# Attention run as 32 blocks over four score banks, and the output projection cut into two halves, in a hybrid encoder

**Trace summary.** How to read it: one execution, slowest core, us unless ns; L and a number is a source line. 1 busy time by engine, 2 the same in 40 slices (tenths; PEclk the granted TensorE clock), 3 DMA queues, 4 the chain that set the end, 5 groups by cost and what they waited for, 6 DMA issues and landing times.

```text
span 3432.5 us, 55792 instructions
## 1 busy us (share of the span) xinstructions
PE 3042.6 (89%) x21176; PEld 2289.2 (67%) x21176; DVE 1132.7 (33%) x1904; ACT 1114.4 (32%) x1661; POOL 1347.8 (39%) x844
## 2 busy tenths in 40 slices
PE   5976789999997778999999668999999967889997
PEld 3742668887783266887777237688787724768875
DVE  3567430001357651000136754100014674410001
ACT  3443223223344322233244332322324432233322
POOL 3410435554440044555534013455453302355543
PEclk8997889999998788999999879999999987999999
DMA  3330212232232111223224021222232402122223
GB/s 108 100 74 23 54 50 89 95 96 84 86 105 49 37 40 60 93 98 94 87 85 115 21 47 37 74 98 93 85 98 81 117 1 51 51 74 98 98 85 99
DMA packets 211847, 259.87 MB, mean 76 GB/s; under 512 B 142848, under 2 KB 151040, under 8 KB 211136
## 3 DMA queue, kind: packets, MB, share of 16 engines
q1 hardware_dynamic: 210608, 255.01, 24.6%
q10 hardware_dynamic: 1040, 2.10, 0.2%
HBM read 229.67 MB, written 27.39 MB: 75 GB/s over the span
## 4 chain that ended last, share of the span: by engine, by line
PE 34%; issue 34%; POOL 18%; DVE 12%; POOLq 1%; ACT 1%; DMA 1%; DVEq 0%; SPq 0%; ACTq 0%
POOL Wlo L879 13%; PE bank L1396 5%; PE bank L1397 5%; PE bank L1398 5%; PE bank L1604 4%; POOL A_lo L884 3%; PE bank L1575 3%; DVE stat L1159 2%; DVE prod L1198 1%; DVE XS L1201 1%; PE bank L1591 1%; PE bank L1651 1%; PE bank L1679 1%; PE bank L1698 1%; PE bank L1666 1%
## 5 line engine op out<-in xcount | busy, mean ns | idle before, releaser
L879 POOL TENSOR_TENSOR Wlo<-Wraw,Whi 128x1024 fp32r<-128x1024 f32 (+2 forms) x400 | 931.7, 2330 | 1158.0 <-ACT Whi L543 1157.5
L1396 PE MATMUL bank<-H_hi,Whi 128*128 128x512 f32 x2304 | 931.2, 404 | 56.1 <-POOL H_lo L884 31.1
L1397 PE MATMUL bank<-H_lo,Whi 128*128 128x512 f32 x2304 | 907.5, 394 | 0.0
L1398 PE MATMUL bank<-H_hi,Wlo 128*128 128x512 f32 x2304 | 907.4, 394 | 0.0
L543 ACT ACTIVATE Whi<-Wraw 128x1024 fp32r<-128x1024 f32 (+2 forms) x400 | 412.8, 1033 | 1301.6 <-PE bank L1398 1288.1
L1396 PEld LDWEIGHTS bank<-H_hi,Whi 128*128 128x128 f32 x2304 | 438.5, 190 | 175.2 <-POOL H_lo L884 48.8
L1397 PEld LDWEIGHTS bank<-H_lo,Whi 128*128 128x128 f32 x2304 | 439.0, 191 | 97.1 <-issue 9.5
L1398 PEld LDWEIGHTS bank<-H_hi,Wlo 128*128 128x128 f32 x2304 | 438.6, 190 | 93.7
L1345 DVE TENSOR_TENSOR tmp<-SG,bank 128x512 f32<-128x512 f32 x88 | 60.6, 688 | 893.7 <-PE bank L1398 893.7
L1396 PE MATMUL bank<-A_hi,Whi 128*128 128x512 f32 x704 | 279.3, 397 | 1.8 <-POOL Wlo L879 0.8
L1398 PE MATMUL bank<-A_hi,Wlo 128*128 128x512 f32 x704 | 275.7, 392 | 0.0
(11 more groups left out here) (168 smaller groups left out, 3393.3 us busy)
## 6 DMA issues: line engine op xcount, KB each, us to landing
Wraw<-w_gu SPq DMA_DIRECT2D x176, 512.0 KB, 3.2
Wraw<-w_in SPq DMA_DIRECT2D x80, 512.0 KB, 3.2
Wraw<-w_down SPq DMA_DIRECT2D x64, 448.0 KB, 3.3
Wraw<-w_out SPq DMA_DIRECT2D x32, 512.0 KB, 3.3
Wraw<-w_down SPq DMA_DIRECT2D x32, 512.0 KB, 3.5
nd<-NA SPq DMA_DIRECT2D x32, 256.0 KB, 2.9
ad<-NA SPq DMA_DIRECT2D x32, 256.0 KB, 3.2
AT<-ad SPq DMA_DIRECT2D x64, 128.0 KB, 2.5
```

Of the source, the lines that this page charges most:

```text
L879: e.tensor_tensor(Wlo[:, slot, 0:width], Wraw[:, slot, 0:width], Whi[:, slot, 0:width].bitcast(F32), ALU.subtract).then_inc(w_lo, 1)
L1396: e.matmul(out_, w[0], a[0], start=first, stop=False)
L1397: e.matmul(out_, w[0], a[1], start=False, stop=False)
L1398: return e.matmul(out_, w[1], a[0], start=False, stop=last)
```

**Starting point.**

- Median of 3 runs: 3437.92 us (3435.01 to 3440.07)
- Profiled execution: 3434.36 us; its span, first to last instruction, 3432.5 us
- Busy in the span: TensorE 3042.6 us (89%), VectorE 1132.7 (33%), ScalarE 1114.4 (32%), GpSimd 1347.8 (39%)
- Mean granted TensorE clock: 0.938 of full speed
- DMA: 259.87 MB, mean 76 GB/s

**Computes.**

```python
def attend(q_blk):                       # 128 queries
    s = jnp.einsum('bqhd,bkhd->bhqk', q_blk, k).astype(jnp.float32) * scale
    p = jax.nn.softmax(s, axis=-1).astype(v.dtype)
    return jnp.einsum('bhqk,bkhv->bqhv', p, v)
...
m = jnp.where(strict, jnp.einsum('bhnid,bhnjd->bhnij', kb, k) * decay, 0.0)
sol = lax.linalg.triangular_solve(m, rhs, left_side=True, lower=True, unit_diagonal=True)
...
x = x + jnp.concatenate([y_mla, y_gdn], axis=-1) @ w_out[l]
hn = rms_norm(x, norm_ffn[l])
```

**Change tried.**

- **Attention is one run of 32 blocks.** Block g belongs to the head pair g // 8, query block g % 8 // 2 and head g % 2, so the two heads of a pair alternate. Banks 0 and 1 become score banks too (`SCORE`), and TensorE issues scores three blocks ahead. After every second block `weighted` multiplies V of both heads by the two blocks that have been evicted: 8 products with 128 columns, into the two halves of bank 6 or 7. There are 16 such pieces. PT holds four blocks.
- **Solve steps** are spread over blocks 0 to 27 (`g * 34 // 28`); step 34 is done by GpSimd, after it has made `Wlo` of the first two output blocks, which ScalarE splits at blocks 3 and 5.
- **The output projection** becomes two halves of eight tiles with 12 products each: `out_tile(0, j)` over the attention rows, `out_tile(1, j)` over the delta-rule rows. Weights are loaded by halves (`load_out`). Tiles 0 to 3 of the first half stand right behind attention, tile 4 between the two rounds of solve products, tiles 5 and 6 behind the recurrence's last chunk, tile 7 behind the last transposes, which now go to bank 6. Every half tile is added to X by itself.
- Weight block loads 2 and 3 stand on SP's queue ahead of the stores of the solve, and loads 4 and 5 ahead of the AT loads of the recurrence.

The diff, cut; of functions that are written anew, only the new lines stand here. They come in the order SyncE, ScalarE, GpSimd, VectorE, TensorE.

```diff
+OUT_FIRST = 5
+BLOCKS_ATT = HEADS * 4
...
-T_GU = T_OUT + KD
+T_GU = T_OUT + 2 * KD
...
+SCORE = bank[2:4] + bank[0:2]
+def block_of(g):
+    return g // 8, g % 8 // 2, g % 2
...
-        load_pair(0, B_OUT, W_OUT, w_out, BW)
+        def load_out(b):
+            e.wait_ge(w_lo, it * BLOCKS + (B_OUT + b + 1))
+            half = slice(b // 4 * S, (b // 4 + 1) * S)
+            src = w_out[bass.ds(L * KD + b % 4 * 2, 2), :, half]
+            e.dma_start(Wraw[:, b % 2, :].rearrange("p (j n) -> p j n", j=2), src.rearrange("j p n -> p j n"))\
+                .then_inc(w_loaded[b % 2], 16)
+        for b in range(2):
+            load_out(b)
...
+        for b in range(2, 4):
+            load_out(b)
...
+        for b in range(4, 6):
+            load_out(b)
         wait_attended(e, it)
...
-        loads(B_OUT, W_OUT, w_out, BW, 1)
+        for b in range(6, W_OUT):
+            load_out(b)
...
-            e.wait_ge(pv_done[1], it * PAIRS + hp + 2)
+            e.wait_ge(pv_done, it * 16 + (4 * hp + 4))
             alone(e)
...
+            e.activation(H_hi[:, hp, :], bank[6 + hp % 2][:, :], ACT.Copy).then_inc(yhi_ready, 1)
+        g0 = it * BLOCKS_ATT
+        def evict(g):
+            hp, j, odd = block_of(g)
+            e.wait_ge(pt_psum, g0 + (g + 1))
+            if g >= 4:
+                e.wait_ge(pv_done, it * 16 + (g // 2 - 1))
+                alone(e)
+            e.activation(PT[:, j % 2 * 2 + odd, :], bank[4 + g % 2][:, :], ACT.Copy).then_inc(pt_ready, 1)
+        for g in range(BLOCKS_ATT):
+            e.wait_ge(bias_ready, g0 + (g + 1))
+            if g >= 2:
+                e.wait_ge(pt_psum, g0 + (g - 1))
+            e.activation(PEXP[:, g % 2, :], SCORE[g % 4][:, :], ACT.Exp, bias=stat[:, g % 4, 1:2],
+                         scale=ATT_SCALE, accum_out=stat[:, g % 4, 2:3]).then_inc(exp_ready, 1)
+            if g:
+                evict(g - 1)
+            if g == 3:
+                split_w(B_OUT, 0, BW, after_tile(T_KN + HEADS - 1))
+            elif g == 5:
+                split_w(B_OUT + 1, 1, BW, after_tile(T_V + S // P - 1))
+            if g % 8 == 4 and g > 8:
+                outputs_high(g // 8 - 1)
+        evict(BLOCKS_ATT - 1)
         outputs_high(PAIRS - 1)
-        for b in range(2):
-            split_w(B_OUT + b, b, BW, None)
+        for b in range(2, 4):
+            split_w(B_OUT + b, b % 2, BW, after_tile(T_OUT + 2 * (b - 2) + 1))
...
+        split_w(B_OUT + 4, 0, BW, after_tile(T_OUT + 5))
         out_high(3)
+        split_w(B_OUT + 5, 1, BW, after_tile(T_OUT + 7))
+        for i in range(0, KD, 2):
+            split_w(B_OUT + 6 + i // 2, i // 2 % 2, BW, after_tile(T_OUT + KD + i + 1))
+            for j in range(i, i + 2):
+                wait_tile_out(e, it, T_OUT + KD + j)
+                e.wait_ge(sq_used, q0 + (Q_FFN + j + 1))
                 alone(e)
+                e.activation(sq[:, j % 2, :], x_tile(s, j), ACT.Square).then_inc(sq_ready, 1)
...
+        k0 = it * 64
+        for i in range(2):
+            low_w(B_OUT + i, i, BW)
+        e.wait_ge(w_lo, b0 + (B_OUT + 4))
+        b = slice(CH, P)
+        e.wait_ge(solve_step, k0 + 64)
+        e.tensor_tensor(SYS[b, :, :, :], XS[b, :, :, :], BT[b, :].rearrange("p (k a) -> p k a", k=2).unsqueeze(3)
+                        .to_broadcast([CH, 2, HALF, HALF]), ALU.mult).then_inc(tt_made, 1)
...
-        for b in range(2):
-            low_w(B_OUT + b, b, BW)
+        for b in range(2, 4):
+            low_w(B_OUT + b, b % 2, BW)
...
-        for i in range(4):
+        for i in range(3):
             out_low(i)
-        with e.Fori(0, W_OUT // 2) as half:
-            i = half * 2
-            for j in range(2):
-                low_w(i + (B_OUT + 2 + j), j, BW)
+        low_w(B_OUT + 4, 0, BW)
+        out_low(3)
+        for b in range(5, W_OUT + 2):
+            low_w(B_OUT + b, b % 2, BW)
...
+                                BT[f, :].rearrange("p (k a) -> p k a", k=2).unsqueeze(3).to_broadcast(full),
+                                ALU.mult).then_inc(tt_made, 1)
+        def maximum(g):
+            e.wait_ge(sc_ready, g0 + (g + 1))
+            e.tensor_reduce(stat[:, g % 4, 0:1], SCORE[g % 4][:, :], AX_X, ALU.max).then_inc(max_ready, 1)
+        def bias(g):
+            e.wait_ge(max_ready, g0 + (g + 1))
+            e.tensor_scalar(stat[:, g % 4, 1:2], stat[:, g % 4, 0:1], -ATT_SCALE, None, ALU.mult)\
+                .then_inc(bias_ready, 1)
+        for g in range(2):
+            maximum(g)
+            bias(g)
+        for g in range(BLOCKS_ATT):
+            e.wait_ge(exp_ready, g0 + (g + 1))
+            e.reciprocal(stat[:, g % 4, 3:4], stat[:, g % 4, 2:3]).then_inc(rsum_ready, 1)
+            e.wait_ge(rsum_ready, g0 + (g + 1))
+            e.tensor_scalar(PEXP[:, g % 2, :], PEXP[:, g % 2, :], stat[:, g % 4, 3:4], None, ALU.mult)\
+                .then_inc(prob_ready, 1)
+            if g + 2 < BLOCKS_ATT:
+                maximum(g + 2)
+                bias(g + 2)
+            if g % 8 == 4 and g > 8:
+                outputs_low(g // 8 - 1)
+            for i in range(g * 34 // 28, min((g + 1) * 34 // 28, 34)):
+                solve(i)
         outputs_low(PAIRS - 1)
+        def residual(t, b, k):
+            e.wait_ge(tile_ready, t0 + t + 1)
+            xt = X[:, bass.ds(s, 1), bass.ds(k, 1), :].rearrange("p o k t -> p (o k t)")
+            e.tensor_tensor(xt, xt, bank[b][:, :], ALU.add).then_inc(tile_free[b], 1)
+        def out_residual(ph, j):
+            residual(T_OUT + ph * KD + j, j % 2, j)
+        for j in range(4):
+            out_residual(0, j)
...
+        for j in range(4, OUT_FIRST):
+            out_residual(0, j)
...
-                e.scalar_tensor_tensor(z, pairs(bank[0][:, x * SW:(x + 1) * SW]), PAR[:, C_GN:C_GN + 1], z,
+                e.scalar_tensor_tensor(z, pairs(bank[0 if i < 3 else 6][:, x * SW:(x + 1) * SW]), PAR[:, C_GN:C_GN + 1], z,
...
+        out_residual(0, 5)
         out_gate(3)
...
+        out_residual(0, 6)
+        out_residual(0, 7)
+        for j in range(KD):
+            out_residual(1, j)
...
+        g0 = it * BLOCKS_ATT
+        def scores(g):
+            hp, j, odd = block_of(g)
+            if g >= 4:
+                e.wait_ge(exp_ready, g0 + (g - 3))
+            elif g >= 2:
+                wait_tile_out(e, it, T_V + g)
+            e.matmul(SCORE[g % 4][:, :], QH[:, 2 * hp + odd, j * P:(j + 1) * P], KH[:, 2 * hp + odd, :],
+                     start=True, stop=True).then_inc(sc_ready, 1)
+        def weighted(m):
+            hp, j = m // 4, m % 4
+            e.wait_ge(pt_ready, g0 + (2 * m + 2))
+            if j == 0 and hp >= 2:
+                e.wait_ge(ylo_ready, it * PAIRS + hp)
             alone(e)
             for k in range(4):
-                mm = e.matmul(bank[6][64 * odd:64 * odd + 64, :], V[:, k, h * DV:(h + 1) * DV], PT[:, k, :],
-                              start=(k == 0), stop=(k == 3))
-            mm.then_inc(pv_done[odd], 1)
+                for odd in range(2):
+                    mm = e.matmul(bank[6 + hp % 2][odd * CH:(odd + 1) * CH, j * P:(j + 1) * P],
+                                  V[:, k, (2 * hp + odd) * DV:(2 * hp + odd + 1) * DV],
+                                  PT[:, j % 2 * 2 + odd, k * P:(k + 1) * P], start=(k == 0), stop=(k == 3))
+            mm.then_inc(pv_done, 1)
+        for g in range(3):
+            scores(g)
+        for g in range(BLOCKS_ATT):
+            if g + 3 < BLOCKS_ATT:
+                scores(g + 3)
+            e.wait_ge(prob_ready, g0 + (g + 1))
+            if g >= 2:
+                e.wait_ge(pt_ready, g0 + (g - 1))
+            for k in range(4):
+                mm = e.transpose(bank[4 + g % 2][:, k * P:(k + 1) * P], PEXP[:, g % 2, k * P:(k + 1) * P], c("eye"))
+            mm.then_inc(pt_psum, 1)
+            if g >= 2 and g % 2 == 0:
+                weighted(g // 2 - 1)
+        weighted(BLOCKS_ATT // 2 - 1)
+        def out_tile(ph, j):
+            t, b = T_OUT + ph * KD + j, ph * 4 + j // 2
+            weights(B_OUT + b)
+            bank_free(t, j % 2)
+            for k in range(4):
+                mm = three(bank[j % 2][:, :], w_part(b % 2, j % 2 * S + k * P, P),
+                           (H_hi[:, ph * 4 + k, :], H_lo[:, ph * 4 + k, :]), k == 0, k == 3)
+            mm.then_inc(tile_ready, 1)
+        e.wait_ge(exp_ready, g0 + BLOCKS_ATT)
+        wait_attended(e, it)
+        for j in range(4):
+            out_tile(0, j)
...
+        for j in range(4, OUT_FIRST):
+            out_tile(0, j)
...
+        for j in range(OUT_FIRST, 7):
+            if j == 6:
+                e.wait_ge(y_ready, it * 8 + 6)
+            out_tile(0, j)
         e.wait_ge(osc_ready, it * 4 + 4)
-        e.wait_ge(y_ready, it * 8 + 6)
         alone(e)
         for x in range(2):
             for p, h, rows in heads():
                 a = x * SW + p * CH
-                mm = e.matmul(bank[0][rows, a:a + CH], OSC[rows, x, columns(p)], c("eye_pair", rows),
```

(14 more changed lines are left out.)

140 lines of the change are left out of this document (7 added, 133 removed).

**Predicted.** It took attention to be bound by TensorE and VectorE taking turns. Attention -34.1 and output projection -6.6 made -40.7 us a pass, -163 in four: 3434.4 to 3271 us, range 3225 to 3338.

**Effect.** The kernel now needs 4.8% less time.

Three rounds on one chip: 3436.56 us before, **3272.64 us after** (3269.37 to 3274.62), ratio 0.9521 with a 95% interval of 0.9504 to 0.9537. The forecast was 3271. The profiled execution has a span of 3271.5 us at a mean granted clock of 0.957, against 3432.5 and 0.938: 161.0 us less.

The account below looks back on a forecast made before the run.

Parts of the forecast that it names:

- (a): Attention: four score banks, scores three blocks ahead and cut PV remove VectorE's whole wait for scores, -38.0 us a pass.
- (b): Attention: solve step 34 moves from VectorE to GpSimd, -2.3 us a pass.
- (d): Attention: GpSimd's added work slows VectorE operations with two SBUF inputs, +5 us a pass, between 0 and 9.4.
- (c): End of attention: a shorter last PV after VectorE's last scaling, -2.8 us a pass (-1.9 to -4.5).
- The change of tiling mode: PV in attention: switching tiling mode drains TensorE, so 16 changes a pass instead of 8 could cost something; no size given.
- (e): Last blocks of attention: TensorE runs dry during step 33 and its clock falls, +4 us a pass (0 to +8).
- The clock in attention "above 0.9": Attention: a sign to look for, TensorE's granted clock above 0.9; 0.8 or less would prove the prediction wrong.
- The first rival: Attention: at a low TensorE clock half of the 38.0 us wait stays; 21.7 us gained a pass, 3348 us, chance 0.17.
- The projection: Output projection in two halves, partly filling idle TensorE time: -6.6 us a pass (0 to -10).
- The H_lo wait: After attention: TensorE must wait for H_lo of the last heads, formerly hidden by the solve's cross products, +1.6 us a pass.
- the first four half tiles: Right after attention: four half tiles of the output projection newly on the path, +10.9 us a pass.
- The ends of the range: Whole kernel: all terms together reach from -27 to -52 us a pass, 3326 to 3226 us.

Follow-up runs that it names:

- e2_two_banks: The changed kernel with the old two score banks and scores two blocks ahead instead of three; 3332.54 us, ratio 0.9723.
- e5_before_four_banks: The kernel before with four score banks and scores three blocks ahead, PV still a whole head at a time; 3362.44 us, ratio 0.9790.
- e3_pv_by_head: The changed kernel with each PV piece issuing four products of one head, then four of the other, instead of alternating; 3278.58 us, ratio 0.9568.
- e6_attention_only: The changed kernel's attention with the old output projection, whole and after the recurrence, so without weight splits in attention; 3290.37 us, ratio 0.9586.

**Why the prediction was right, by its own steps.**

**(a), the alternation, -38.0: right in kind, 3.6 too large.** The wait fell to one a pass, as said. But the sum took the whole row, and one of its 16 waits was the start-up wait for the very first score, which no order of blocks takes away. -34.4 is what there was to win, and all of it was won. e2_two_banks and e5_before_four_banks show that neither the banks nor the cut PV would have done it alone, and that a forecast by the banks only would have been 19 us a pass off. The reason given, that no score stands behind a whole PV any more, is what the rows of e5_before_four_banks show; those of e2_two_banks add that with only two scores ahead even a piece of PV in front costs.

**(b) and (d), step 34 to GpSimd and its contention, -2.3 and +5: right in size together, for a cruder reason.** By the groups of instructions the scalings took 19.2 us instead of 16.8, the solve's additions 17.3 instead of 15.1 and its products 16.4 instead of 15.1; less the 2.3 of step 34 that is +3.6, where +2.7 was forecast; as busy time, in which overlapping records count once, it is +2.0. GpSimd's three operations took 8.6 us, not 9.4. The middle of a range of 0 to 9.4 was a lucky choice: the rule seen here (one VectorE operation held to the end of each GpSimd operation) gives, here, 6.8 of GpSimd's 8.6 us; two scalings of the kernel before took 1.2 us over their usual 0.49 as well, under GpSimd's fills of TT, so the groups grew by less than 6.8. It also says what the prediction missed, that (b) is a loss taken by itself.

**(c), the end, -2.8: too cautious.** The last PV went from 5.32 to 1.09 us, -4.2, inside the range named, near its far end: the two halves of the array work at once, and TensorE was at 2.4 GHz. e3_pv_by_head gives the part of the side-by-side order, 1.55 - 1.09. The change of tiling mode that the prediction named as a possible cost shows none here: in the timeline of the changed kernel a piece of PV runs from 247.18 to 248.27, and the next score starts at 248.20.

**(e), the dry stretch, +4: there, its size open.** VectorE goes from a held scaling at 309.57 through steps 32 and 33 to 320.85 before it serves the next block; TensorE is busy 1.34 us in 315 to 320, and the clock is 0.50 until 325. But the cost does not show as VectorE's wait for scores: two PV products, a few transposes at half rate, and a wait of 2.2 us for an exponential. That wait, 1.5 us more than before, is all that the rows price; the rest was not separated.

**The clock in attention "above 0.9": wrong.** It was 0.85 in the mean (0.83 to 0.87 over the passes), against 0.80. The sum rested on it only where (a) takes 2.3 us of TensorE for a block at 2.4 GHz, and that came out even so: 74.71 / 32 = 2.3, since PV is cheaper side by side. The first rival rested on the clock, and it fell for another reason than the one given: even at 0.85 TensorE has 75 us of work for 103, so it is seldom the later one.

**The projection, -6.6: right over four passes (-6.4), for terms read in pass 1, where it is -4.1.** The H_lo wait was 1.68 us (1.6 forecast), the first four half tiles 11.1 (10.9), and all from attention's end to the cross products 20.1 us instead of 5.4, so +14.7 where 14.2 was forecast. The second half began 4.0 us later relative to that (3.1), and the rest gained 22.7 (23.9). Each term was within 1.2 us; their sum is small, so 2.5 of 6.6 went in that pass. That the mean of the four passes comes within 0.2 us is partly luck: the passes differ by 3.3 us, and the terms were read in one of them. e6_attention_only adds what the prediction booked in attention: inside it, these halves cost 2.5 us for their residues, and by ratios and stages some 5 a pass are left of them.

Together, in attention: (a) was 3.6 too much. Against it VectorE's own work grew by 2.0 where (b) and (d) had 2.7, (e) shows 1.5 of its 4, and the end with the small gaps won 4.2 where (c) had 2.8. That these cancel to within 1.1 us was not foreseen. Attention came out at 102.9 for 104 and the span 161 shorter for 163. Over the four passes both sums of stages won a little more than forecast in all (167.3 for 163), and the 6.3 us lost elsewhere, for which the prediction had no term, bring that to 161.

**The ends of the range** were added up loosely: the terms' own bounds give -24.8 and -54.8 a pass, not -27 and -52. The result does not depend on it.

**To carry to other kernels.**

When two engines take turns, ask for both what stands between two items of the late engine's queue and how many results may wait: here each cure alone left nearly half of the wait. Where a wait is put down to a missing buffer, look at what stood in front in the queue: in e2_two_banks the bank had been free for 3.6 us in the turn shown. Before a value of a stage is multiplied by the number of passes, look at the other passes: here one stretch won 4.1 us in the first and 6.6 to 7.4 in the others. Before moving an elementwise step to GpSimd to relieve a VectorE that is the bound, price it by GpSimd's duration, not by what VectorE saves. And look for idle gaps of one or two us in front of a chain on TensorE: filling two of them with work already at hand gave 26 us, twice the gaps' own length, and the clock stayed up behind them.

**What the runs showed of the hardware that was not expected.**

In attention each GpSimd operation held one VectorE operation on SBUF until its own end (0.28 to 2.40, 0.43 to 1.75, 0.48 to 3.89 us); the ones after it had their usual length. In the whole trace every such operation that began under GpSimd ended 0.14 to 0.55 us after it, by its size, and none that read PSUM was held. Two 64-column halves of the array with the same rows, fed in alternation in fp32, took 1.09 us for 16 records, where the order by halves took 1.55. And a wait of 1.7 us before a run of small products went with a granted clock of 0.66 in their 5 us, against 1.00 without the wait.
